# A bias product contracted over 64 rows in pairs and moved behind the third weight chunk, with two weight splits moved to GpSimd, in a decoder block with 32 experts

## The edit

The bias table becomes 128 x 1024: the upper 64 rows hold the gate half (32 rows of high parts, 32 of low parts), the lower 64 rows the up half, and there are no zero rows. `expert` has the expert's row in all four groups of 32 rows. The bias is added by four matmuls that contract over 64 rows each, alternately over the upper and the lower rows, and alternately into a gate and an up bank. They stand behind the third chunk, after `turn_hidden`; the first chunk's first matmuls now start the banks. With that the waits for the clamps (`s_gate`, `s_up`) and for the low part of the tokens (`s_gl`) move into the first chunk, and at the start of `gate_up` the high part (`s_gh`) is waited for. Ahead of the loop, GpSimd instead of VectorE makes the low parts of chunks 8 and 9, and ScalarE picks the second expert after the high parts of chunks 8 to 11.

```diff
         iota_i = slab("iota_i", 39 * KB, [P, P + TT + K4], I32)
-        bias_raw = slab("bias_raw", 40 * KB, [2 * E, 2 * D])
+        bias_raw = slab("bias_raw", 40 * KB, [4 * E, D])
 
...
 
-        bias = slab("bias", 160 * KB, [P, 2 * D], F32R)
+        bias = slab("bias", 160 * KB, [P, D], F32R)
         gated_b = slab("gated_b", 160 * KB, [P, 2, SEQ])
...
 
-        def weights_lo(dve, i, m):
-            dve.wait_ge(e_h, chunk_number(i, m) + 1)
-            nc.vector.tensor_tensor(mlo[split_slot(m)][:], mraw[:, raw_slot(m), :],
-                                    mhi[split_slot(m)][:].bitcast(F32), ALU.subtract).then_inc(e_l, 1)
+        def weights_lo(eng, i, m):
+            eng.wait_ge(e_h, chunk_number(i, m) + 1)
+            eng.tensor_tensor(mlo[split_slot(m)][:], mraw[:, raw_slot(m), :],
+                              mhi[split_slot(m)][:].bitcast(F32), ALU.subtract).then_inc(e_l, 1)
 
...
                                 sp.dma_start(b_raw[n * E:(n + 1) * E, :], b_down[0]).then_inc(s_b3, 16)
-                            for half in range(2):
-                                rows = slice(E * half, E * half + E)
-                                sp.dma_start(bias_raw[rows, :], b_gate_up[0]).then_inc(s_br, 16)
+                            for part in range(4):
+                                rows = slice(E * part, E * part + E)
+                                sp.dma_start(bias_raw[rows, :], b_gate_up[0][:, D * (part // 2):D * (part // 2) + D]
+                                             ).then_inc(s_br, 16)
 
...
                     sp.wait_ge(s_bh, 1)
-                    sp.wait_ge(s_bl, 1)
+                    sp.wait_ge(s_bl, 2)
                     load_gate_up(sp, 0, 5, 9)
...
                     nc.gpsimd.memset(pick[:], 0.0).then_inc(s_pk, 1)
-                    for half in range(2):
-                        rows = slice(E * half, E * half + E)
-                        pool.wait_ge(s_pk, 1 + half)
+                    for part in range(4):
+                        rows = slice(E * part, E * part + E)
+                        pool.wait_ge(s_pk, 1 + part)
                         nc.gpsimd.tensor_copy(pick[rows, 0:ITEMS].rearrange("p (b e) -> p b e", e=E),
                                               ident[rows, rows].unsqueeze(1).to_broadcast([E, TT, E])).then_inc(s_pk, 1)
-                    pool.wait_ge(s_pk, 3)
+                    pool.wait_ge(s_pk, 5)
                     pool.wait_ge(s_yl, KD)
...
                     pool.wait_ge(s_iota, 2)
-                    pool.wait_ge(s_merge, KD)
-                    nc.gpsimd.memset(bias[2 * E:, :].bitcast(F32), 0.0).then_inc(s_pk, 1)
-                    pool.wait_ge(s_pk, 4)
                     for t in range(TT):
...
 
+                    pool.wait_ge(e_l, chunk_number(-1, 7) + 1)
+                    for m in (8, 9):
+                        weights_lo(pool, -1, m)
                     pool.wait_ge(s_store, 16 * TT)
...
                     nc.scalar.activation(b_out[:], b_raw[:], ACT.Copy).then_inc(s_b3h, 1)
-                    act.wait_ge(s_br, 32)
+                    act.wait_ge(s_br, 64)
                     act.wait_ge(s_merge, KD)
-                    nc.scalar.activation(bias[0:2 * E, :], bias_raw[:], ACT.Copy).then_inc(s_bh, 1)
+                    nc.scalar.activation(bias[:], bias_raw[:], ACT.Copy).then_inc(s_bh, 1)
 
                     def pick_expert(i):
                         nc.scalar.activation(expert[:], ones_row[:], ACT.Copy, scale=pick[:, bass.ds(i, 1)]).then_inc(s_exp2, 1)
 
-                    act.wait_ge(s_pk, 4)
+                    act.wait_ge(s_pk, 5)
                     act.wait_ge(s_on1, 3)
...
                     nc.scalar.activation(ex4, d4, ACT.Exp).then_inc(s_ex4, 1)
-                    weights_hi(act, -1, 8)
+                    for m in range(8, 12):
+                        weights_hi(act, -1, m)
                     pick_expert(1)
-                    weights_hi(act, -1, 9)
-                    for m in range(10, 14):
+                    for m in range(12, 14):
                         weights_hi(act, -1, m)
...
                     dve.wait_ge(s_bh, 1)
-                    nc.vector.tensor_tensor(bias[E:2 * E, :], bias_raw[E:2 * E, :], bias[E:2 * E, :].bitcast(F32),
-                                            ALU.subtract).then_inc(s_bl, 1)
+                    for half in range(2):
+                        rows = slice(HALF * half + E, HALF * half + 2 * E)
+                        nc.vector.tensor_tensor(bias[rows, :], bias_raw[rows, :], bias[rows, :].bitcast(F32),
+                                                ALU.subtract).then_inc(s_bl, 1)
                     dve.wait_ge(t_grp, MIX + 1)
...
 
-                    weights_lo(dve, -1, 8)
                     nc.vector.tensor_tensor(slot_is[:], iota[:, 0:P].unsqueeze(1).to_broadcast([P, K4, P]),
...
                     nc.vector.tensor_scalar(index[:, 0:ITEMS], target[:], 2, None, ALU.logical_shift_right).then_inc(s_index, 1)
-                    weights_lo(dve, -1, 9)
+                    dve.wait_ge(e_l, chunk_number(-1, 9) + 1)
                     weights_lo(dve, -1, 10)
...
 
+                    def add_bias():
+                        for m in range(2):
+                            for part in range(2):
+                                rows = slice(HALF * part, HALF * part + HALF)
+                                pe.matmul(gate_up_bank[:, 2 * part + m, :], expert[rows, :], bias[rows, m * GW:(m + 1) * GW],
+                                          start=False, stop=False)
+
                     def gate_up(i, m0, first=False):
                         pe.wait_ge(s_exp2, i + 1)
-                        for n in range(4):
-                            if not first and n % 2 == 0:
-                                pe.wait_ge((s_gate, s_up)[n // 2], i)
-                            pe.matmul(gate_up_bank[:, n, :], expert[:, :], bias[:, n * GW:(n + 1) * GW], start=True, stop=False)
                         if not first:
-                            pe.wait_ge(s_gl, i)
+                            pe.wait_ge(s_gh, i)
                         for k in range(KD):
...
                                 for n in range(4):
-                                    pe.matmul(gate_up_bank[:, n, :], xgT_hi[:, k, :], w_hi[:, n, :], start=False, stop=False)
+                                    if k == 0 and not first and n % 2 == 0:
+                                        pe.wait_ge((s_gate, s_up)[n // 2], i)
+                                    pe.matmul(gate_up_bank[:, n, :], xgT_hi[:, k, :], w_hi[:, n, :], start=(k == 0), stop=False)
                                     pe.matmul(gate_up_bank[:, n, :], xgT_hi[:, k, :], w_lo[:, n, :], start=False, stop=False)
+                                if k == 0 and not first:
+                                    pe.wait_ge(s_gl, i)
                                 if first and k == INDEX_WITHIN:
...
                                 turn_hidden(i - 1)
+                            if k == TURN_HIDDEN_AFTER:
+                                add_bias()
 
...
                     first_tokens(3)
-                    pe.wait_ge(s_bl, 1)
-                    pe.wait_ge(s_pk, 4)
+                    pe.wait_ge(s_bl, 2)
+                    pe.wait_ge(s_pk, 5)
                     pe.wait_ge(s_more, 1)
```

## What the kernel has to compute

```python
def expert_block(xb, e):                            # xb: 128 x 1024
    gu = xb @ w_gate_up[e] + b_gate_up[e]           # w: 1024 x 2048, b: 2048
    gate = jnp.minimum(gu[:, :1024], 7.0)
    up = jnp.clip(gu[:, 1024:], -7.0, 7.0)
    hid = (up + 1.0) * gate * jax.nn.sigmoid(1.702 * gate)
    return hid @ w_down[e] + b_down[e]              # w: 1024 x 1024
```

## The kernel as it stood

| | before |
|---|---|
| time, median of 3 runs | 1815.6 us (1815.59 to 1816.55) |
| the profiled execution: its own time / its span in the trace | 1815.51 us / 1813.4 us |
| TensorE matmuls (PE), busy | 1787.1 us, 99% of the span |
| TensorE weight loads (PEld) | 1492.0 us, 82% |
| VectorE (DVE) | 1448.7 us, 80% |
| ScalarE (ACT) | 1101.4 us, 61% |
| GpSimd (POOL) | 709.4 us, 39% |
| mean granted TensorE clock, share of full speed | 0.998 |
| HBM traffic | 282 GB/s over the span |

### Profiler output for the unedited kernel

One profiled execution on the slowest core, in us unless ns is written; L12 is line 12 of the kernel. 1 busy time (PEld: TensorE's weight loads), 2 busy tenths in 40 slices (PEclk: granted clock), 3 DMA queues, 4 the chain that ended last, 5 costly groups with the idle time before them and its releaser, 6 DMA issues.

```text
span 1813.4 us, 23883 instructions
## 1 busy us (share of the span) xinstructions
PE 1787.1 (99%) x8584; PEld 1492.0 (82%) x8584; DVE 1448.7 (80%) x1074; ACT 1101.4 (61%) x901; POOL 709.4 (39%) x392
## 2 busy tenths in 40 slices
PE   8999999999999999999999999999999999999997
PEld 6888888898888887888888888888888888888885
DVE  4336667774334689999999999999999999999997
ACT  4223563343332357777777777777777777777774
POOL 1000102430000015645654665466456546645653
PEclk9999999999999999999999999999999999999999
DMA  5223424014442659999999999999999999999996
GB/s 188 94 93 106 166 78 140 18 31 163 151 129 93 237 192 344 384 371 389 369 376 380 378 377 375 385 376 373 377 381 375 371 388 372 379 375 387 369 367 217
DMA packets 126912, 503.90 MB, mean 278 GB/s; under 512 B 25192, under 2 KB 25400, under 8 KB 93780
## 3 DMA queue, kind: packets, MB, share of 16 engines
q1 hardware_dynamic: 114400, 478.57, 68.7%
q0 software_dynamic: 10128, 24.40, 5.8%
q10 hardware_dynamic: 2340, 0.33, 0.1%
HBM read 485.66 MB, written 26.26 MB: 282 GB/s over the span
## 4 chain that ended last, share of the span: by engine, by line
PE 92%; DVE 4%; ACT 2%; issue 1%; DMA 1%; POOL 0%; SPq 0%; DVEq 0%; POOLq 0%; ACTq 0%
PE PB L2430 12%; PE PB L2431 12%; PE PB L2435 12%; PE PB L2337 11%; PE PB L2447 6%; PE PB L2450 6%; PE PB L2448 6%; PE PB L1997 4%; PE PB L1999 4%; PE PB L1998 4%; PE PB L2130 3%; PE PB L2410 2%; PE PB L2402 1%; PE PB L2396 1%; DVE mlo L524 1%
## 5 line engine op out<-in xcount | busy, mean ns | idle before, releaser
L524 DVE TENSOR_TENSOR mlo<-mraw,mhi 128x2048 fp32r<-128x2048 f32 x384 | 905.3, 2395 | 50.8 <-ACT mhi L520 50.4
L520 ACT ACTIVATE mhi<-mraw 128x2048 fp32r<-128x2048 f32 x384 | 718.9, 1912 | 108.4 <-PE PB L2435 106.2
L2430 PE MATMUL PB<-mhi,xgT_hi 128*128 128x512 f32 x1012 | 397.3, 393 | 1.4 <-DVE mlo L524 1.0
L2431 PE MATMUL PB<-mlo,xgT_hi 128*128 128x512 f32 x1012 | 394.5, 390 | 0.0
L2435 PE MATMUL PB<-mhi,xgT_lo 128*128 128x512 f32 x1012 | 270.8, 389 | 0.0
L902 POOL TENSOR_TENSOR glu<-glu 128x1024 f32<-128x1024 f32 x31 | 76.4, 2466 | 437.6 <-DVE glu L1871 437.6
L2430 PEld LDWEIGHTS PB<-mhi,xgT_hi 128*128 128x128 f32 x1012 | 190.0, 188 | 41.5 <-DVE mlo L524 1.4
L2435 PEld LDWEIGHTS PB<-mhi,xgT_lo 128*128 128x128 f32 x1012 | 189.9, 188 | 39.7
L2431 PEld LDWEIGHTS PB<-mlo,xgT_hi 128*128 128x128 f32 x1012 | 190.2, 188 | 38.9
L2447 PE MATMUL PB<-mhi,hT_hi 128*128 128x512 f32 x496 | 195.8, 395 | 0.0
L2448 PE MATMUL PB<-mlo,hT_hi 128*128 128x512 f32 x496 | 193.1, 389 | 0.0
(11 more groups left out here) (378 smaller groups left out, 2768.2 us busy)
## 6 DMA issues: line engine op xcount, KB each, us to landing
mraw<-in_w_gate_up_dram SPq DMA_DIRECT2D x256, 1024.0 KB, 9.4
mraw<-in_w_down_dram SPq DMA_DIRECT2D x128, 1024.0 KB, 7.3
raw<-in_w_in_dram SPq DMA_DIRECT2D x27, 1024.0 KB, 5.0
qkvT<-in_w_in_dram SPq DMA_DIRECT2D x7, 1024.0 KB, 5.1
qkvT<-in_w_o_gdn_dram SPq DMA_DIRECT2D x4, 1024.0 KB, 5.0
qkvT<-in_w_o_sconv_dram SPq DMA_DIRECT2D x4, 1024.0 KB, 5.0
qkvT<-in_w_mix_out_dram SPq DMA_DIRECT2D x4, 1024.0 KB, 5.1
qkvT<-in_x_dram SPq DMA_DIRECT2D x4, 512.0 KB, 5.1
```

The lines of the kernel that those rows point to most:

```text
L520: nc.scalar.activation(mhi[split_slot(m)][:], mraw[:, raw_slot(m), :], ACT.Copy).then_inc(e_h, 1)
L524: nc.vector.tensor_tensor(mlo[split_slot(m)][:], mraw[:, raw_slot(m), :], mhi[split_slot(m)][:].bitcast(F32), ALU.subtract).then_inc(e_l, 1)
L2430: pe.matmul(gate_up_bank[:, n, :], xgT_hi[:, k, :], w_hi[:, n, :], start=False, stop=False)
L2431: pe.matmul(gate_up_bank[:, n, :], xgT_hi[:, k, :], w_lo[:, n, :], start=False, stop=False)
```

## On the chip

The edit cost 0.97% of the run time.

The changed kernel takes 1833.3 us (median of 4 runs, 1832.72 to 1835.13) against 1815.59 us before on the same chip: a ratio of 1.0097, 95% interval 1.0084 to 1.011. It is 17.7 us slower, where 12.5 us less had been forecast.

What follows compares the result with a forecast made beforehand. TensorE was taken to bound the expert loop; about 0.40 us net over some 29 experts (11.5 us) plus 1 us ahead of the loop gave 1815.6 - 12.5 = about 1803 us, range 1798 to 1816.

Steps and rivals of the forecast that it cites:

- The moved splits help ahead of the loop, about 1 us.: Ahead of the loop: the second expert's first matmul can begin some 2 us sooner; with VectorE then full, 1 us counted.
- Nothing keeps TensorE waiting, so what leaves its stream shortens the span.: In the loop over experts: TensorE is busy 35.20 of 35.20 us per expert, so removing its work saves time.
- The third chunk waits 0 to 0.1 us.: Third chunk, each expert: its low part and its matmuls both come at about 1009.5 us, a stall of 0 to 0.1.
- Run side by side, the pairs save 0.46 us per expert.: Bias matmuls, each expert: a pair on different rows and banks costs about one matmul, so 0.46 of 0.93 us goes.
- The way to the other side: In the loop: pairs run serially with gaps, third chunk's stall grows to 0.2 us, about 1820.6 us; slower given 0.08.

## Looking back

### Why the prediction was wrong

The forecast was 1803 us; 1833.3 were measured. The main cause of the loss is that TensorE now waits for VectorE at two places, once ahead of the loop and once per expert, and at both VectorE is held up by a GpSimd operation on two operands. Of the 17.7 us, 7.65 are the two splits on GpSimd: with them back on VectorE, and nothing else undone, the kernel took 1825.65 us. Most of the other 10 are the loop, where an expert then takes 35.68 instead of 35.41 us, 0.27 x 30 = 8.1 us: a wait of 0.35 us for the low part of the first weight chunk, less the 0.09 us that the pairs save. About 1 us more lies at the first expert. There the bias had filled a wait as well: the first weight matmul starts at 656.44 us in the kernel before, behind the bias, and at 656.43 with the splits back and no bias ahead of it, where it waits for the split of the first expert's tokens; the pairs then come on top. The remaining 1 us was not taken apart.

- **"The moved splits help ahead of the loop, about 1 us."** This step failed. It counted 2 x 2.28 us of VectorE's work as saved and did not ask what GpSimd's work does to VectorE. GpSimd's subtractions took 4.6 us each, and two operations of VectorE on 16 columns, 0.18 us each in the kernel before, lasted 4.56 and 4.54 us beside them. TensorE waited 3.15 us for what VectorE makes behind them, and after that it ran nine matmuls 0.42 to 0.46 us apart instead of 0.23, at a granted clock of 0.50. The page before had the sign of it: GpSimd's additions of one column (line 890) have a mean of 1985 ns. At 682.12 us, beside a clamp of VectorE that reads PSUM, one takes 0.19 us; at 1011.94, beside VectorE's subtractions, 2.08. The Trainium skill ("SBUF — State Buffer", "Who interferes with whom") says that the port pair which VectorE and GpSimd share is an exclusive lock held for the whole instruction; the trace agrees, with 4.56 us for an operation of 0.18.

- **"Nothing keeps TensorE waiting, so what leaves its stream shortens the span."** This step failed, and it decides the loop. As a reading of the kernel before its first half was right, TensorE was busy 35.20 of 35.20 us; the conclusion was not. Moving the bias took 0.93 us of work from the head of gate and up, and that work was covering a wait. In the kernel before, the low part of the first chunk ends at 1004.22 us and the down product at 1004.04; the bias matmuls filled the difference. The prediction looked at the third chunk's low part and took it for granted that the first chunk's was there. It is late because GpSimd's product of the hidden rows (2.40 us) stretches its subtraction from 2.28 to 3.59 us: with that product cut to one column and the rest left out, the subtraction took 2.29 us and this wait was gone. With the move alone, in the kernel before and with its 128-row matmuls, an expert took 35.78 us, 0.37 more than before, and the kernel 1829.06 us.

- **"The third chunk waits 0 to 0.1 us."** The chain was right, down rows copied, then the high part, then the low part, but the term was too small. In the changed kernel it does not show, as the wait at the first chunk comes before it. With GpSimd's product cut to one column the third chunk's low part came 0.08 us late, and that cost 0.3 us per expert (35.60 against 35.30 us with both waits taken away): a wait cost more here than the time by which the operand was late.

- **"Run side by side, the pairs save 0.46 us per expert."** The mechanism was right, the size was not: they do run side by side, four in 0.73 us, but save 0.09 us. Weight loads stop 0.35 us ahead of the 64-row matmuls and 0.37 us behind them. Measured by the time per expert, the pairs gave 0.093 us at the head of gate and up (35.320 against 35.413) and 0.098 behind the third chunk (35.682 against 35.780). The Trainium skill ("TensorEngine Tiling (Array Packing)", "Tiling Modes", key properties) says that changing the tiling mode drains TensorE; the trace agrees with these two stops. The prediction cited the concurrency and did not price the change of mode.

- **The way to the other side** named in the prediction, pairs one after the other with gaps and a longer wait at the third chunk, 1820.6 us, had the sign of the result by another cause. The pairs are not what costs: with the splits back on VectorE and the pairs at the head of gate and up the kernel took 1813.5 us, 0.15% less than before. And with the pairs left behind the third chunk, the splits back and both waits taken away (one hidden column on GpSimd and the others left out, the copy of the down rows behind the third chunk's high part) it took 1812.33 us, an expert 35.30 us.

### What to carry to other kernels

Work at the head of a stage may be covering a wait that the profile of a full engine does not list: before moving it, compare the end of the stage ahead with the time at which every input of the next matmuls is ready, the first one above all. Before giving work from VectorE to GpSimd, look for operations of either engine that last many times their usual duration, and price the new neighbour by what VectorE must do meanwhile. Price packed matmuls between matmuls of full height with the stop ahead and the stop behind, which here took 0.37 of the 0.46 us that running side by side would have saved.

### What the runs showed of the hardware

- VectorE operations of 16 columns last as long as the GpSimd subtraction beside them: 4.56 and 4.54 us instead of 0.18. It hits one with two operands in SBUF (SCALAR_TENSOR_TENSOR) and one with a single operand there (TENSOR_SCALAR). A subtraction of 128 x 2048 took 4.6 us on GpSimd and 2.29 on VectorE. VectorE's subtraction for the tokens' low part, which has one operand in PSUM, was not held up: it took its usual 1.22 us beside GpSimd's product of the hidden rows, and that took 2.40 us for half as many columns.
- Two 64-row matmuls of 512 columns on different rows and banks ran side by side (four in 0.73 us, where four of 128 rows took 1.09), but four of them among 128-row matmuls save 0.09 us of 0.93.
- TensorE's granted clock fell after the wait ahead of the loop. The windows of the changed kernel show a granted clock (the third number from the end) of 0.80 in the stretch with the 3.15 us wait and the slow index products, then 0.50, the level of 1.2 GHz, and full speed again by 684 us. With the splits back on VectorE it stayed at 1.00 from 668 to 680 us:

```profile
671.00:678.20 7.20, 4.14 (x17) 3.79 (x17) 6.83 (x18) 0.40 (x2) 0.39 (x1) 0.80 0.47 157
678.20:681.70 3.50, 3.50 (x9) 2.74 (x9) 3.17 (x6) 1.40 (x1) 1.42 (x1) 0.50 0.00 0
684.00:688.00 4.00, 4.00 (x19) 3.30 (x18) 2.40 (x2) 1.92 (x1) 0.00 (x0) 1.00 1.02 373
```
